# Transposing loads in place of PE transposes and ACT copies ahead of the output projection

## The diff under test

The own tiles 0 to 15 no longer go through `gated`, `psb[6]` and `gated_T`. Two transposing loads, one from `ATT` and one from `YR`, each a tile of 128x512 bf16, write `gT2` directly; they wait until the `mix` that read the same buffer is done. The sample tile keeps the PE transposes and the ACT copy.

```diff
@@ sp_output: tile_in(q) @@
             sl = q % 2
-            if q >= 2:
-                e.wait_ge(s_ytr, q - 1)
             if q < SMP:
-                e.dma_start(out=yrb2[sl], in_=YR[q * 128:(q + 1) * 128, :]).then_inc(s_at[sl], 16)
-                e.dma_start(out=att_t2[sl], in_=ATT[q * 128:(q + 1) * 128, :]).then_inc(s_at[sl], 16)
+                if q >= 2:
+                    e.wait_ge(s_mix, 2 * (q - 1))
+                for k, src in enumerate((ATT, YR)):
+                    e.dma_start_transpose(out=gT2[sl][:, 512 * k:512 * k + 512].rearrange("p (c t) -> p c t", c=4),
+                                          in_=src[q * 128:(q + 1) * 128, :]).then_inc(s_gt[sl], 16)
@@ pe_output @@
         def gated(q):
-            if q:
-                e.wait_ge(s_yT, q)
-            if q < SMP:
-                e.wait_ge(s_at[q % 2], AT0 + 32 * (q // 2 + 1))
-            else:
-                e.wait_ge(s_at[q % 2], AT0 + 32 * (q // 2) + 16)
-                e.wait_ge(s_yrb, 1)
+            e.wait_ge(s_at[q % 2], AT0 + 16)
+            e.wait_ge(s_yrb, 1)
...
         def mix(q):
-            e.wait_ge(s_yT, q + 1)
+            if q < SMP:
+                e.wait_ge(s_gt[q % 2], 32 * (q // 2 + 1))
+            else:
+                e.wait_ge(s_yT, 1)
...
-        gated(0)
         e.wait_ge(s_wo, 128)
         for q in range(4):
             mix(q)
-            gated(q + 1)
...
                 mix(a)
-                if a + 1 < NQ:
-                    gated(a + 1)
+                if a + 1 == SMP:
+                    gated(SMP)
@@ act_output @@
         def gated_T(q):
-            e.wait_ge(s_ytr, q + 1)
-            if q >= 2:
-                e.wait_ge(s_mix, 2 * (q - 1))
+            e.wait_ge(s_ytr, 1)
+            e.wait_ge(s_mix, 2 * (q - 1))
             e.activation(out=gT2[q % 2], in_=psb[6], func=AF.Copy).then_inc(s_yT, 1)
...
-        gated_T(0)
         for q in range(4):
-            gated_T(q + 1)
...
-                if a + 1 < NQ:
-                    gated_T(a + 1)
+                if a + 1 == SMP:
+                    gated_T(SMP)
@@ pool_output: gate() @@
-            e.wait_ge(s_ytr, SMP - 1)
```

More of the change, by code:

```diff
@@ L1566, in build @@
     s_ot = sem("sample_ret_in")
+    s_gt = [sem("heads_transposed_in%d" % i) for i in range(2)]
     s_gvar = sem("group_var")
```

## The program it belongs to

```python
heads = jnp.concatenate([o_att.reshape(B, T, W_ATT), y_ret], axis=-1).astype(x.dtype)
mix = jnp.einsum('bte,ed->btd', heads, w_out)
x1  = layernorm(ALPHA * x + mix, ln1_g, ln1_b)
h   = jnp.square(jax.nn.relu(jnp.einsum('btd,df->btf', x1, w_up)))
y   = layernorm(ALPHA * x1 + jnp.einsum('btf,fd->btd', h, w_down), ln2_g, ln2_b)
```

## Baseline

| | us |
|---|---|
| median of 3 runs | 1246.46 (1244.03 to 1250.36) |
| the profiled execution | 1245.22 |
| its span (slowest core, 4) | 1243.6 |
| spans of the 8 cores | 1211.6 to 1243.6 |
| PE busy | 1058.4 (85%) |
| DVE busy | 532.6 (43%) |
| ACT busy | 387.9 (31%) |

### Profiler output for the unedited kernel

One profiled execution on the slowest core, in us unless ns is written; L12 is line 12 of the kernel. 1 busy time (PEld: TensorE's weight loads), 2 busy tenths in 40 slices (PEclk: granted clock), 3 DMA queues, 4 the chain that ended last, 5 costly groups with the idle time before them and its releaser, 6 DMA issues.

```text
span 1243.6 us, 21951 instructions; the slowest of 8 cores (1211.6 to 1243.6 us)
## 1 busy us (share of the span) xinstructions
PE 1058.4 (85%) x6864; PEld 538.9 (43%) x6982; DVE 532.6 (43%) x1143; ACT 387.9 (31%) x615; POOL 432.8 (35%) x590
## 2 busy tenths in 40 slices
PE   2989779999569998887526899989998999989997
PEld 0445345544335555454312344434444444445343
DVE  0233233434647888888615005520355025710043
ACT  0213222222026667776603332123211321123100
POOL 2044343320004666668510570027300750036200
PEclk9989899999669999999567899999999999989999
DMA  9984958995245567673889993139522872138001
GB/s 156 159 129 81 139 105 163 193 166 137 63 109 140 139 150 174 173 182 101 171 169 249 173 157 70 69 84 153 94 85 76 141 139 78 41 70 138 15 34 51
DMA packets 83294, 152.82 MB, mean 123 GB/s; under 512 B 10508, under 2 KB 37896, under 8 KB 82160
## 3 DMA queue, kind: packets, MB, share of 16 engines
q0 software_dynamic: 27584, 74.27, 38.3%
q1 hardware_dynamic: 53288, 68.74, 19.7%
q10 hardware_dynamic: 2312, 8.41, 1.7%
HBM read 189.98 MB, written 35.66 MB: 181 GB/s over the span
## 4 chain that ended last, share of the span: by engine, by line
PE 64%; DMA 13%; DVE 7%; issue 6%; POOL 4%; ACT 3%; POOLq 1%; SPq 0%; DVEq 0%; another core or an unknown queue 0%; ACTq 0%
PE pp L1739 18%; PE pp L1714 16%; PE pp L592 13%; DMA arenaX<-w_in 4%; PE pp L1687 4%; PE pp L568 4%; DMA vp<-arenaY 2%; PE pp L1300 2%; DMA arenaZ<-ln2b 2%; DMA ATT<-arenaY 2%; DMA arenaY<-xgrp 1%; POOL arenaY L1967 1%; PE pp L1728 1%; DVE arenaY L762 1%; DMA arenaX<-xpair 1%
## 5 line engine op out<-in xcount | busy, mean ns | idle before, releaser
L592 PE MATMUL pp<-arenaX,arenaY 128*128 128x512 bf16 (+2 forms) x1019 | 234.6, 370 | 11.6 <-issue 5.4
L1714 PE MATMUL pp<-arenaY 128*128 128x512 bf16 x998 | 232.0, 387 | 11.8 <-ACT arenaY L1794 9.6
L1967 POOL TENSOR_TENSOR arenaY<-arenaY 128x512 bf16<-128x512 f32 x128 | 132.7, 1036 | 263.5 <-ACT arenaY L1811 262.5
L1739 PE MATMUL pp<-arenaX,arenaY 128*128 128x512 bf16 x1002 | 221.5, 379 | 1.3 <-issue 0.2
L1714 PEld LDWEIGHTS pp<-arenaY 128*128 128x128 bf16 x1024 | 99.1, 99 | 128.8 <-issue 20.4
L1739 PEld LDWEIGHTS pp<-arenaX,arenaY 128*128 128x128 bf16 x1024 | 99.7, 98 | 118.4 <-issue 0.4
L592 PEld LDWEIGHTS pp<-arenaX,arenaY 128*128 128x128 bf16 x1080 | 97.2, 98 | 117.3 <-issue 25.8
L1377 ACT ACTIVATE arenaX<-pp,negm 128x1024 bf16<-128x1024 f32 x96 | 106.9, 1114 | 97.5 <-PE pp L1300 90.5
L848 POOL TENSOR_TENSOR arenaY<-arenaY 128x256 bf16<-128x256 f32 (+4 forms) x76 | 47.1, 619 | 251.4 <-DVE arenaY L762 250.4
L1811 ACT ACTIVATE arenaY<-pp 128x512 f32<-128x512 f32 x128 | 76.4, 597 | 163.6 <-PE pp L1714 123.5
L568 PE MATMUL pp<-arenaY,arenaX 128*128 128x512 bf16 x384 | 97.4, 407 | 28.3 <-DMA arenaX<-w_in 23.5
(11 more groups left out here) (197 smaller groups left out, 1283.9 us busy)
## 6 DMA issues: line engine op xcount, KB each, us to landing
arenaY<-w_up POOLq DMA_DIRECT2D x64, 512.0 KB, 6.7
arenaX<-VV SPq DMA_DIRECT2D x69, 130.0 KB, 4.0
arenaY<-xgrp POOLq DMA_DIRECT2D x8, 1024.0 KB, 15.5
arenaX<-w_down POOLq DMA_DIRECT2D x8, 1024.0 KB, 12.5
arenaX<-w_in POOLq DMA_DIRECT2D x7, 1024.0 KB, 27.0
arenaX<-xpair POOLq DMA_DIRECT2D x13, 512.0 KB, 13.0
arenaZ<-xo SPq DMA_DIRECT2D x10, 512.0 KB, 4.4
y_p<-arenaZ ACTq DMA_DIRECT2D x10, 512.0 KB, 2.8
```

What stands on the lines that cost most here:

```text
L592: ins = e.matmul(out[:, c0:512], lhsT=x_t[:, c, :], rhs=wj[j][:, c, c0:512], start=c == 0, stop=c == 7)
L1714: ins = e.matmul(ps[use % 4], lhsT=wup[rk % 4][:, k % 2, c, :], rhs=x1T[:, c, :], start=c == 0, stop=c == 7)
L1739: ins = e.matmul(ps[use % 4], lhsT=hT[:, c, t * 128:(t + 1) * 128], rhs=wdn[:, c, half * 512:(half + 1) * 512], start=c == 0, stop=c == 31)
L1967: e.tensor_tensor(out=hT[:, k, :], in0=relu_t[hk % 2], in1=relu_t[hk % 2], op=ALU.mult).then_inc(s_hT, 1)
```

## Timing with the edit

The edit cost 1.8% of the run time.

The changed kernel took 1270.33 us (median of 4 runs, 1261.27 to 1274.75), the kernel before on the same chip 1248.41 us: a ratio of 1.0176 (95% interval 1.0127 to 1.0226), 22 us slower. The forecast was 1242.7 us, at most 1257.

A forecast was written before the change was run, and what follows sets the result against it. The prediction took PE to bound the 16 rounds, and loads and then DVE to bound the stage's start. Its terms, -4.8 - 1.5 + 2.5 = -3.8 us, gave 1242.7 us, range 1232 to 1257.

The forecast's parts named there:

- the rounds should see no new wait: In the 16 rounds: new loads start about 36 us ahead of use, so even a 21.6 us load would fit.
- The strongest way to slower: Stage start: first eight transposing loads take about 5 us each in turn; 12 to 15 us later, about 1256 us.
- The forecast of 1.0 us net for this stretch: Stage start, tiles 0 to 3: earlier mixes give back 1.5 us, later LN parameters cost 2.5 us.
- The gain in the rounds: Rounds, tiles 5 to 15: without PE transposes PE is free 11 x 0.44 = 4.8 us earlier, all on the path.

## Looking back

### Why the prediction was wrong

**The main cause.** Four of the 32 transposing loads, those of tiles 4 and 5, run while POOL's loads of `w_down` and `w_up` keep the DMA engines full. With both under way the core's DMA rate collapses: on the slowest core to 21 to 61 GB/s for 10.5 us, where the same 60 us before the change moved 166 GB/s in the mean. So the first up projection waits for a `w_up` block that lands in 29.5 us, where the median is 6.2, and PE, which uses a block up in 57.1 / 16 = 3.6 us, sits idle: 21.2 us on the slowest core, 15.2 us in the mean. With plain loads of the same rows in the same places the kernel took 1235.12 us against 1240.2 us, with tiles 0 to 5 on PE transposes and only the later tiles transposing 1235.59 us, and with tiles 4 and 5 transposing as well 1252.53 us.

**The step that failed: "the rounds should see no new wait", since even a landing of 21.6 us would fit.** It put what the new loads do to other transfers at nothing, without a reason. The prediction asked whether the new load would come in time for its own reader. It did: on the slowest core no `mix` of the rounds waited for its load. What it did not ask was who shares the DMA engines with it. The profile before showed them full in that stretch: the weights' queue had 88.9% of their time in the 60 us from 680 us on, with `up(0)` starting at 689.4. Tiles 4 and 5 are used in the rounds, but their loads are issued before the first up projection, and the prediction priced them as if they belonged to the calm rounds. The price it left out is the 23.9 us between the start of the first up projection and the fifth `mix`.

**The strongest way to slower had the wrong place.** This rival of the forecast put a loss of 12 to 15 us on the start: the `mix` of tiles 0 to 3 and the LN parameters late. The first `mix` was indeed about 14 us late on the slowest core (19.6 us behind the first tile load in place of 5.7), but there it cost next to nothing, since DVE waited for the LN parameters in either kernel; the way up to `up(0)` grew by 1.6 us. The forecast of 1.0 us net for this stretch (1.5 gained, 2.5 lost) was close. The LN parameters were issued about 14 us later behind the first tile load and landed in 9.6 us in place of 21.2, so most of their delay was made good.

**The gain in the rounds is there, but half was given back.** The forecast took 4.8 us off for the PE transposes of eleven tiles. Eight PE transposes fewer do shorten a round from 18.16 to 17.71 us; eleven times that is 4.9 us. The slowest core shows 2.6 us from `mix(4)` to the end. The second and third up projections took 1.0 and 1.4 us more (57.0 to 58.1 us, 56.8 to 58.2 us): PE idles 3.9 us ahead of the second one in both kernels, and then its granted clock stays longer at its lower level, 0.50, which is 1.2 GHz of 2.4. Inside these two up projections PE idles under 0.3 us. Windows of 2 us of PE from the start of the second up projection (us, busy, granted clock, DMA share, GB/s), before and then after:

```profile
823.00:825.00 2.00, 2.00 (x5) 0.50 0.40 164
825.00:827.00 2.00, 2.00 (x8) 0.67 0.30 41
827.00:829.00 2.00, 1.95 (x10) 1.00 0.55 221
```

```profile
848.30:850.30 2.00, 2.00 (x5) 0.50 0.40 164
850.30:852.30 2.00, 2.00 (x6) 0.50 0.00 0
852.30:854.30 2.00, 2.00 (x7) 0.65 0.01 4
```

Over all eight cores the third up projection took 57.0 us in the mean before, 58.0 in the change and 58.0 with plain loads in the same places, so there it does not hang on the transposing loads. The second took 56.9, 57.6 and 57.0 us; single cores range from 55.2 to 58.4. What the clock's return depends on was not tried.

**Three rivals that fell.** The new order and waits: with plain loads under exactly the same waits the kernel is 0.4% faster than before. The number of small packets: plain loads in 256-byte pieces, 2400 packets on the queue in the same 60 us against 2464, leave a ratio of 0.9997 and waits for `w_up` of at most 1.2 us. The third, that the transposing loads are slow wherever they stand, falls with the kernel that transposes tiles 6 to 15 alone: 0.9963, where plain loads throughout gave 0.9961.

**What stays open.** Where in the DMA path the time goes is not shown: on the slowest core the load queue's packets took it (44.3% of the engines' time against 9.3% for plain pieces of the same bytes), on core 5 that queue took 14.9% and single weight packets lasted about 10 us. With the loads of tiles 4 and 5 held until `w_down` had landed, the kernel was 1.0040 of before, and PE still waited 1.4 to 9.4 us by core for `w_up`. Whether `w_down` counts for what it is or only for the fuller queues, and whether the transposing loads of other cores take part, was not separated. That the tiles 0 to 3 add to the loss is likely from the ratios (1.0176 against 1.0120), but the intervals overlap.

The Trainium skill, page "Advanced Engine Details and Errata", section "X-Bar Transpose (TRN2)", says that transpose DMAs are as fast as regular ones. In the rounds the traces come near to that: the loads of tiles 6 to 15 took 2.7 to 3.5 us from issue to landing in the median of a core as transposing loads and 2.2 to 2.4 us as plain loads in the same places, and the times of the kernels do not differ (0.9963, 0.9961). Beside the weight loads the measurement differs and decides: up to 42.8 us to landing on the slowest core, where no plain load of `ATT` took over 21.6 us before.

### What to carry to other kernels

Price a load by the engines that it shares as well as by its reader's slack: look at the DMA share and the other queue's rate in the stretch where it will be *issued*, which can be a stage earlier than where it is used. Transposing loads belong in calm stretches: here, issued between weight streams, they took 8 PE transposes and an ACT copy off each tile for a gain of 0.4%, and four of them placed beside the streams cost 17 to 19 us. If only part of the tiles meets the crowded stretch, keep the old path for those.

### What the runs showed of the hardware

- A transposing load of 128x512 bf16 takes 1.2 us of SP's queue in calm (a plain one 0.32 to 0.45) and lands in 2.7 to 3.5 us in the median (a plain one 2.2 to 2.4); beside the weight loads it held the queue up to 16.05 us and landed in up to 51.0 us, both in the kernel that transposes from tile 4 on.
- It adds 400 packets to a plain load's count (12,800 over 32 loads), and between 683 and 700 us core 4 moved 85 GB/s (before the change 197) while the packets of that queue lasted 96.6% of the engines' time and the weights' 35.1%; packets of two queues can be open on an engine together:

```profile
DMA packets 1238, 1.45 MB, mean 85 GB/s; under 512 B 1079, under 2 KB 1079, under 8 KB 1106
...
q1 hardware_dynamic: 1085, 0.37, 96.6%
```

- On the slowest core, rounds 0.45 us shorter were followed by a second and a third up projection 1.0 and 1.4 us longer, with PE's granted clock at 0.50 for longer at their start.
